# One set of finding products for the two experts of a pass, with list columns copied side by side

**Profiler page.** One profiled execution on the slowest core, in us unless ns is written; L12 is line 12 of the kernel. 1 busy time (PEld: TensorE's weight loads), 2 busy tenths in 40 slices (PEclk: granted clock), 3 DMA queues, 4 the chain that ended last, 5 costly groups with the idle time before them and its releaser, 6 DMA issues. The chain is left out here.

```text
span 3788.4 us, 48571 instructions
## 1 busy us (share of the span) xinstructions
PE 3324.4 (88%) x15211; PEld 2149.6 (57%) x15212; DVE 1612.7 (43%) x4034; ACT 999.7 (26%) x2075; POOL 201.4 (5%) x206
## 2 busy tenths in 40 slices
PE   3987897997999988997999999957899799999985
PEld 1744464885878755874444444435587444444443
DVE  2354526664656536445222222244644522222225
ACT  2154424332323235322111111103532211111111
POOL 0000000000000000000111111100000011111110
PEclk7877897998999999998999999988999899999997
DMA  3200110664454230313799999943031279999974
GB/s 125 79 23 29 45 31 31 188 204 140 137 181 146 93 129 15 84 62 118 312 408 399 399 401 402 364 180 118 15 82 63 114 315 411 400 403 390 396 280 195
DMA packets 287419, 749.21 MB, mean 198 GB/s; under 512 B 25915, under 2 KB 167613, under 8 KB 231076
## 3 DMA queue, kind: packets, MB, share of 16 engines
q1 hardware_dynamic: 234276, 629.44, 43.7%
q0 software_dynamic: 27648, 67.51, 4.5%
q10 hardware_dynamic: 25344, 50.33, 4.0%
HBM read 721.67 MB, written 58.72 MB: 206 GB/s over the span
## 5 line engine op out<-in xcount | busy, mean ns | idle before, releaser
L2599 PE MATMUL up_ps<-experts,x_turned 128*64 128x512 f32 (+1 forms) x2256 | 691.7, 619 | 21.6 <-DMA experts<-in_w_up_dram 21.5
L258 DVE TENSOR_TENSOR pieces_lo<-weights,pieces_hi 128x512 fp32r<-128x512 f32 (+1 forms) x468 | 314.9, 684 | 464.9 <-ACT pieces_hi L252 463.5
L2599 PEld LDWEIGHTS up_ps<-experts,x_turned 128*64 128x64 f32 (+1 forms) x2256 | 259.6, 159 | 376.5 <-issue 375.8
L252 ACT CAST pieces_hi<-weights 128x512 fp32r<-128x512 f32 (+1 forms) x468 | 283.3, 615 | 637.9 <-PE gate_ps L270 166.7
L2623 PE MATMUL y_ps<-experts,hid_turned 128*64 128x512 f32 (+1 forms) x1128 | 345.7, 601 | 1.6 <-ACT hid_turned L2693 1.6
L2774 DVE TENSOR_TENSOR hid_seats<-up_ps,gated 128x256 f32<-128x256 f32 x94 | 57.6, 613 | 598.2 <-ACT gated L2686 598.2
L268 PE MATMUL gate_ps<-h_hi,pieces_hi 128*128 128x512 f32 x624 | 249.1, 399 | 31.9 <-DVE pieces_lo L258 31.9
L268 PE MATMUL products<-h_hi,pieces_hi 128*128 128x512 f32 x464 | 195.6, 422 | 65.7 <-DVE pieces_lo L258 65.7
L270 PE MATMUL gate_ps<-h_hi,pieces_lo 128*128 128x512 f32 x624 | 246.4, 395 | 0.0
L269 PE MATMUL gate_ps<-h_lo,pieces_hi 128*128 128x512 f32 x624 | 245.9, 394 | 0.0
L2623 PEld LDWEIGHTS y_ps<-experts,hid_turned 128*64 128x64 f32 (+1 forms) x1128 | 117.4, 154 | 222.3 <-issue 222.3
(11 more groups left out here) (428 smaller groups left out, 5165.1 us busy)
## 6 DMA issues: line engine op xcount, KB each, us to landing
experts<-in_w_gate_dram SPq DMA_DIRECT2D x141, 1024.0 KB, 8.8
experts<-in_w_up_dram SPq DMA_DIRECT2D x141, 1024.0 KB, 14.3
experts<-in_w_down_dram SPq DMA_DIRECT2D x141, 1024.0 KB, 16.3
ada_weights<-in_w_ada_dram ACTq DMA_DIRECT2D x48, 1024.0 KB, 5.3
rows_sb<-results SPq DMA_DIRECT2D x16, 2048.0 KB, 23.7
weights<-in_w_in_dram SPq DMA_DIRECT2D x57, 512.0 KB, 4.2
weights<-in_w_in_dram SPq DMA_DIRECT2D x12, 2048.0 KB, 10.4
weights<-in_w_out_dram SPq DMA_DIRECT2D x6, 2048.0 KB, 8.4
```

The source lines that it names most:

```text
L252: act.copy(self.like(view, self.hi[:, i % self.BUFFERS, :, :]), view).then_inc(s["hi_ready"], 1)
L258: dve.tensor_tensor(lo, view, hi.bitcast(F32), ALU.subtract).then_inc(s["lo_ready"], 1)
L2599: made = pe.matmul(up_ps[part, b, :].rearrange("p (h n) -> p h n", h=2), xT[:, b, k, part], experts.up(b + i)[:, :, k, :], start=(k == 0), ...
```

**Timings so far.**

| what | value |
| --- | --- |
| median of three runs | 3799.68 us (3796.66 to 3802.82) |
| profiled execution | 3790.24 us, span 3788.4 us |
| TensorE busy (products) | 3324.4 us, 88% |
| VectorE busy | 1612.7 us, 43% |
| up products of the experts, 2256 records | 691.7 us busy, 21.6 us idle ahead of them |
| finding products, 1176 records | 142.6 us busy, 250 ns each |
| bytes moved by DMA | 749.21 MB, 198 GB/s over the span |

**Computes.**

```python
    scores = jax.nn.sigmoid((xt @ router_w).astype(jnp.float32))
    ...
    _, eidx = lax.top_k(jnp.where(emask, sel, -jnp.inf), TOP_K)
    ...
    def run_block(args):
        e, toks, ws = args
        xb = x_pad[toks]
        hb = jax.nn.silu(xb @ w_gate[e]) * (xb @ w_up[e])
        return (hb @ w_down[e]) * ws[:, None]
```

**Patch.** VectorE copies the `info` columns of the pair's two experts into one tile `picked`, just ahead of the matching of that step. TensorE then multiplies each of the four seat matrices with all six columns at once, where it had one set of four products for each expert; each expert's half of the result is read from its own half of the partitions, at its own three columns. TensorE no longer loads the pair's expert numbers into registers.

```diff
--- before.py
+++ after.py
@@ -2445,6 +2445,7 @@
     with ExitStack() as ctx:
         seats = prog.sb(ctx, "seats", [P, 2, TT, P])
         note = prog.sb(ctx, "note", [P, P, 3])
+        picked = prog.sb(ctx, "picked", [P, TT, 2, 3])
         read_at = ctx.enter_context(nc.sbuf_tensor(f"read_at_{prog.stages}", [P, 2], mybir.dt.uint32))
         write_at = ctx.enter_context(nc.sbuf_tensor(f"write_at_{prog.stages}", [P, 2], mybir.dt.uint32))
         x = prog.sb(ctx, "x_seats", [P, 2, D])
@@ -2565,14 +2566,18 @@
             def _(pe):
                 def find(r, b):
                     j = 2 * r + b
-                    es = experts_of(pe, r, b)
+                    es = experts_of(pe, r, b) if b == 0 else []
                     pe.wait_ge(s["matched"], j + 1)
                     if past(j, 1):
                         pe.wait_ge(s["noted"], j)
-                    for i, e in enumerate(es):
-                        for t in range(TT):
-                            last = pe.matmul(find_ps[:, 4 * i:4 * i + 3], seats[:, b, t, :], info[:, t, bass.ds(e, 1), :],
+                    for t in range(TT):
+                        if b == 0:
+                            last = pe.matmul(find_ps[:, 0:3], seats[:, b, t, :], info[:, t, bass.ds(es[0], 1), :],
                                              start=(t == 0), stop=(t == TT - 1))
+                        else:
+                            last = pe.matmul(find_ps[:, 0:6], seats[:, b, t, :],
+                                             picked[:, t, :, :].rearrange("p i n -> p (i n)"), start=(t == 0),
+                                             stop=(t == TT - 1))
                     last.then_inc(s["found"], 1)
 
                 def turn(r, b):
@@ -2735,6 +2740,9 @@
                     es = experts_of(dve, r, b)
                     if past(j, 2):
                         dve.wait_ge(s["found"], j - 1)
+                    if b == 1:
+                        for i, e in enumerate(es):
+                            dve.tensor_copy(picked[:, :, i:i + 1, :], info[:, :, bass.ds(e, 1), :])
                     for t in range(TT):
                         for i, e in enumerate(es):
                             part = ALL if b == 0 else halves[i]
@@ -2749,12 +2757,12 @@
                     if past(j, 2):
                         dve.wait_ge(gathered[b], 16 * r)
                     for i, part in enumerate((ALL,) if b == 0 else halves):
-                        last = dve.tensor_scalar(read_at[part, b:b + 1], find_ps[part, 4 * i:4 * i + 1], float(ABSENT),
+                        last = dve.tensor_scalar(read_at[part, b:b + 1], find_ps[part, 3 * i:3 * i + 1], float(ABSENT),
                                                  None, ALU.add)
                     last.then_inc(s["read_noted"], 1)
                     for i, part in enumerate((ALL,) if b == 0 else halves):
                         last = dve.tensor_copy(note[part, bass.ds(j, 1), :].rearrange("p a n -> p (a n)"),
-                                               find_ps[part, 4 * i:4 * i + 3])
+                                               find_ps[part, 3 * i:3 * i + 3])
                     last.then_inc(s["noted"], 1)
 
                 def copy(r, b):
```

**Forecast.** The prediction took expert weight transfers to bound the routed stage, with TensorE following. Of 44 us freed on TensorE, 4 us from idle DMA and 2 us from first and last passes come back: 6 us off, 3794 us, range 3774 to 3803.

**Outcome.** Run time stayed within half a per cent, down by 0.32%.

The changed kernel takes 3786.93 us (median of 9 runs, 3777.25 to 3790.41); the kernel before, run beside it, takes 3797.22 us (9 runs, 3788.91 to 3802.82). The ratio is 0.9968, with a 95% interval of 0.9956 to 0.9979: some 10 us faster, between 8 and 17. The profiled execution took 3779.78 us, its span is 3778.0 us.

The account below looks back on a forecast made before the run.

Parts of the forecast that it names:

- What bounds the pass: Routed stage: expert weight transfers at 399 GB/s set the 26.70 us pass, and TensorE, busy 98.97 of 100 us, follows.
- The price of the products: Pair's finding products on TensorE: 16 records of 1.85 us become 8 of 0.95 us, 0.90 us a pass, 44 us in all.
- The copies on VectorE cost nothing: Two added copies per pass take some 0.3 us on VectorE, busy 28 of 100 us; nobody waits for the matching.
- What comes back: Routed stage: of the 44 us freed, 6 us shorten the kernel, 4 from idle DMA and 2 from first and last passes.
- 4 us from time in which DMA is idle: DMA isn't busy for about 0.01 of the 1250 us of 47 passes, 12 us at most, of which 4 are taken.
- 2 us from the first and last passes of two layers: In the first and last passes of two layers no transfer runs against the products, so some 2 us are saved.
- The bound on that term: DMA engines busy 0.99 of the time at 399 GB/s leave about 0.01 of 1250 us, 12 us at most.
- The way to a slower kernel: Longer waits bring 8.78 us products, not 7.09, in 30 more passes: 51 us against 44 saved, 3807 us; slower, chance 0.09.

**Why the prediction was right in most steps, and where it was off.**

The forecast was 3794 us (3774 to 3803), within 0.2% of the kernel before as the likeliest case (chance 0.55); measured were 3786.93 us, 10.3 us or 0.3% under the kernel before (3797.22 us in the same rounds). The time lies in the range, and it is the less likely case (faster by over 0.2%, chance 0.36) that came.

**What bounds the pass: right, and the main cause of the outcome.** The prediction said that the expert weights' transfers set the pass of the routed stage and TensorE follows, though TensorE was busy 99 us in 100. The change frees about 44 us of TensorE's work, and 42.9 us of that turn up as waiting for weights (idle time ahead of the up products 21.6 us before, 64.5 us after), while the mean pass stays at 26.98 us in the first layer (26.99 before) and 27.25 us in the second (27.16 before). Two experiments show it from either side. With TensorE given three more sets of finding products (the matmuls into `find_ps`) in each pass of both kernels, so that it was the slower one, the change was worth 46.0 us (3947.26 against 3901.24 us). With half of the down weights' bytes left out in the second layer, the changed kernel's pass there fell from 27.25 to 25.1 us with no wait at all. The Trainium skill, Perfetto Trace Analysis, section Identifying the Most-Contended Engine, calls matmul occupancy a poor measure of the distance to the roofline; here, at 99 us busy in 100, it was a poor sign of which of the two sets the pass, too.

**The price of the products: right.** The prediction put it at 0.90 us a pass and 44 us in all. The first pass of each layer, where no weights are waited for, went from 26.0 to 25.1 us; with three more sets of finding products in both kernels an undisturbed pass went from 28.7 to 27.8 us.

**The copies on VectorE cost nothing: right, with the size off.** They take 0.49 us a pass, not 0.3; with the copies made and the pair's products left as they were the kernel took 3793.95 us against 3796.41 us (ratio 0.9992, 0.9982 to 1.0002).

**What comes back: mis-sized.** This is the term that failed: 4 us from time in which DMA is idle and 2 us from the first and last passes of two layers, 6 us in all. It measured 10.3 us (8 to 17 by the interval). The start of each layer's stage alone gave some 3 us: from the first matching to the pair's first up product it went from 36.8 to 33.9 us in the first layer and from 36.7 to 32.4 us in the second, and it takes 33.8 us in both when only the first three passes are changed. There the first finding products of the pair of experts run at half the clock (3.57 us, now 1.84), and ahead of the second ones TensorE no longer stands idle for 1.16 us while its sequencer loads the pair's expert numbers. The prediction priced neither. The end gave nothing: from the last up product to the last output it is 10.8 us in both kernels.

The remaining 3 to 4 us would fit the prediction's 4 us, but no trace shows where they lie: in the profiled pair the passes behind the first up product are some 2 us longer, not shorter. With one set of products for the pair in the first three passes of each layer alone the kernel was 4.6 us faster (ratio 0.9989, 0.9979 to 1.0000), with one set in all later passes alone 7.2 us (0.9981, 0.9969 to 0.9993), so the later passes do give something back; by which mechanism is open. Their mean length is the same within 0.1 us in the traces, and 46 times 0.1 us is already what is looked for.

**The bound on that term was read from a weak row.** The prediction took a DMA share of 0.99, at 399 GB/s, for 1% of idle time. With three more sets of finding products in each pass of the kernel before, where TensorE set the pass and no weights were waited for, the rate was a tenth lower (361 GB/s) and the share still 0.93. In some windows it reads over 1 (1.01 at 418 GB/s in the changed kernel, 3100 to 3150 us). So the share is no exact measure of the room that is left. What showed the bound was the wait that ended last ahead of the product, not the share.

**The way to a slower kernel: it didn't happen.** The prediction feared that longer waits would bring the lower granted clock in more passes, since a product behind a wait of 0.61 us had taken 8.78 instead of 7.09 us. The waits tripled (21.6 to 64.5 us), and the number of up products over 7.4 us stayed at 13 (six and seven by layer before, five and eight after). Each of them stood behind a wait, but 15 of the 26 waits of 1.6 us and more in the changed kernel were followed by 7.1 us.

**What to carry to other kernels.**

Where two engines are within a few per cent of each other, a saving on the one that follows is worth its price only until the other binds: here some 3 us at the start of each layer's stage, then little of the 0.9 us a pass. Look at what the engine does next after the stretch that you shorten; if that is a product which waits for a load even a little, the saving goes into this wait. To find out which of two sets the pace, load one a little more or a little less: finding products made four times instead of once, in both versions, brought 46 us to light where 10 had been seen, and a seventh fewer bytes took the wait away. Price the start of a stage by its own rows: the same products cost twice as much there, and register loads that are hidden later stood in the way.

**What the runs showed of the hardware.**

- TensorE's granted clock did not follow its idle time alone. With half of the down weights left out, passes of 25.1 us and no wait, it was 1.00 in every window shown. The changed kernel had 1.00 in a window with TensorE 8% idle. The kernel before with three more sets of finding products in each pass, with no idle time at all, had 0.95, and 40 of its up products were slow, 38 of them right behind four sets of narrow finding products (3.5 us of them). In the kernels before and after, all 13 slow up products stood behind a wait for weights. The slow stretch is at the lower of the two levels, 1.2 GHz instead of 2.4: the records of the single expert's up product follow each other in 0.85 us instead of 0.43. The Trainium skill, TensorE: Matmul & The Clock Gate, section HAM oscillation — how this bites in real kernels, tells of a kernel in which each wait for DMA brings the lower rate; in the changed kernel 11 of 26 waits of 1.6 us and more did.
- In windows of 100 us, a DMA share of 0.92 to 0.97 at 356 to 377 GB/s goes with no waiting for weights; in the kernels before and after, with waits, it is 0.97 to 1.01 at 389 to 419 GB/s. In the routed stage of the changed kernel no window of 50 us moved over 422 GB/s. The Trainium skill, DMA: Bandwidth & Descriptors, section Bandwidth, gives 425 GB/s for a single large transfer of 16 MB on one core; no window of 50 us here reaches it.
- Two register loads on TensorE's sequencer, 0.30 us each with the address work behind them, fill the 1.16 us in which TensorE stood idle at the start of the stage. In later passes, with the same loads, there was no idle time ahead of the finding products.
- A product of three columns and one of six cost the same, 0.95 us for eight records: at this width the count of products matters, not their columns.
